# PEER expert gathers in an eight-core transformer block: rows of head pair 1 lent to the other heads

## What was changed

Head pair 1 becomes the lender. Its 2048 expert numbers (128 partitions, 16 choices) are spread to all partitions (`spread_lent`), and every other list, but for the first eight choices of pair 0, is searched in them (`search`, `borrow`). A number that is found is pushed beyond the table, so that the gather skips the row, and its own gate is set to 0; its softmax gate is instead put into a matrix for the lender's row (`ask`, `one_hot_rows`, `one_hot_places`, `lent_gates`). The lender's own repeats are dropped in the same way (`lend`). The 16 lender slots are multiplied with all 64 tokens, not one per partition: TensorE turns the u rows, ScalarE copies them back, TensorE takes the products, and the gelu of those times the summed gates is the matrix in place of the diagonal one (`lent_dots`, `lent_gelu`). They stand at slots 26, 28, ..., 56; VectorE takes no dot for them. Pairs 1 and 2 are routed before slot 0, pair 3 before slot 8. The dot writes its products to a scratch tile and no longer over u. There are three more row buffers, 12 in all, and the `gate_end` loads share the semaphores of the rows.

```diff
-ROUTE_BEFORE = [0, 4, 16, 32]
+ALONE = 8
+LENDER = 1
+LENT = TOPK * P
+EXPERTS = NK * NK
+ASKS = {1: 0, 0: TOPK, 2: TOPK + 8, 3: 2 * TOPK + 8}
+NASK = 3 * TOPK + 8
+LEND_AT = [26 + 2 * n for n in range(TOPK)]
+_own = iter([(hg, k) for hg in (0, 2, 3) for k in range(TOPK)])
+PLAN = [(LENDER, LEND_AT.index(s)) if s in LEND_AT else next(_own) for s in range(SLOTS)]
+IDX_MADE = [0, 2, LENDER, 3]
+ROUTE_REST = 8
+TURN_ASKS = 8
+HOT_N = 8
+HOT_CHUNKS = OWN // HOT_N
+G_AT = 12
+EXTRA = 3
...
+        SPOTS = RING + EXTRA
+
+        def spot(s):
+
+            n = s % SPOTS
+            return extra[n] if n < EXTRA else ring[(NCH + n - EXTRA) % RING]
...
+        def wait_spot(eng, s):
+
+            if EXTRA <= s < SPOTS:
+                wait_free(eng, NCH + s - EXTRA)
+            elif s >= SPOTS:
+                eng.wait_ge(v_used, s - SPOTS + 1)
+
+        def wait_rows(eng, s):
+            eng.wait_ge(rows_in[s % SPOTS], 16 * (s // SPOTS + 1))
...
+                hg, k = PLAN[s]
...
-                if s % 8 == 0:
-                    pool.wait_ge(idx_ready, s // 8 + 1)
-                wait_free(pool, at)
-                g.indirect_dma_start(out=ring[at % RING][:, :], out_offset=None, in_=a["experts"],
-                                     in_offset=bass.IndirectOffsetOnAxis(ap=idx[:, s:s + 1], axis=0),
-                                     ).then_inc(rows_in[s % RING], 16)
+                pool.wait_ge(idx_ready, 1 if hg == 0 and k < ALONE else IDX_MADE.index(hg) + 2)
+                wait_spot(pool, s)
+                at = bass.IndirectOffsetOnAxis(ap=idx[:, hg * TOPK + k:hg * TOPK + k + 1], axis=0)
+                if hg == 0 and k < ALONE:
+                    g.indirect_dma_start(out=spot(s)[:, :], out_offset=None, in_=a["experts"],
+                                         in_offset=at).then_inc(rows_in[s % SPOTS], 16)
+                else:
+                    g.indirect_dma_start(out=spot(s)[:, :], out_offset=None, in_=a["experts"], in_offset=at,
+                                         bounds_check=EXPERTS - 1, oob_is_err=False).then_inc(rows_in[s % SPOTS], 16)
...
+            for n in range(2):
+                act.wait_ge(lent_spread, n + 1)
+                f(lent[:, n * D:(n + 1) * D], banks2(4 * n, D), ACT.Copy).then_inc(lent_ready, 1)
+
+            def copy_lent_g(half):
+                act.wait_ge(lent_g_done, (half + 1) * HOT_CHUNKS // 2)
+                f(lent_g.rearrange("p r t -> p t r")[:, half * OWN // 2:(half + 1) * OWN // 2, :],
+                  bank(6 + half).rearrange("p (t r) -> p t r", r=TOPK), ACT.Copy).then_inc(lent_g_ready, 1)
+
+            def lent_gelu(n):
+                act.wait_ge(u_turned, n + 1)
+                if n >= 2:
+                    act.wait_ge(lent_dots_done, n - 1)
+                f(u_t[n % 2][:, :, :], banks2(6, D).rearrange("p (k e) -> p k e", e=P), ACT.Copy).then_inc(u_t_ready, 1)
+                act.wait_ge(lent_dots_done, n + 1)
+                if n >= 2:
+                    act.wait_ge(diag_ready, LEND_AT[n - 2] + 1)
+                f(gel_lent[n % 2][:, :], ps[:, 3, n % 2 * OWN:(n % 2 + 1) * OWN], ACT.Gelu).then_inc(gel_lent_ready, 1)
+            for hg in range(HG - 1):
+                gate_e(hg)
+            dots = 0
...
+                if s == ROUTE_REST:
+                    gate_e(HG - 1)
+                    act.wait_ge(asks_turned, 1)
+                    f(asks_t[:, :, :], ps[:, 3, 0:3 * OWN].rearrange("p (a t) -> p a t", a=3), ACT.Copy).then_inc(asks_t_ready, 1)
+                if s in LEND_AT:
+                    lent_gelu(LEND_AT.index(s))
+                else:
+                    dots += 1
+                    act.wait_ge(dot_ready, dots)
+                    f(gel[:, s:s + 1], dot[:, s:s + 1], ACT.Gelu).then_inc(gelu_ready, 1)
...
+            def spread_lent():
+
+                dve.wait_ge(ident_ready, 1)
+                ids = lent[:, LENT + ASKS[LENDER]:LENT + ASKS[LENDER] + TOPK]
+                v.tensor_tensor(lent_diag[:, :, :], ident[:, :].unsqueeze(1).to_broadcast([P, TOPK, P]),
+                                ids.unsqueeze(2).to_broadcast([P, TOPK, P]), ALU.mult).then_inc(lent_diag_ready, 1)
...
+            def search(hg, n):
+
+                dve.wait_ge(lent_ready, 2)
+                x = ASKS[hg]
+                for at in range(x, x + n, 8):
+                    step.add(v.max_index(found[:, at:at + 8], lent[:, LENT + at:LENT + at + 8], lent[:, 0:LENT + at + 8]))
+                step.sync()
+                return slice(x, x + n), lent[:, LENT + x:LENT + x + n]
+
+            def borrow(hg, n):
+
+                at, ids = search(hg, n)
+                step.add(v.tensor_scalar(not_lent[:, at], found[:, at], float(LENT), None, ALU.is_ge))
+                step.link(v.tensor_scalar(is_lent[:, at], found[:, at], float(LENT), None, ALU.is_lt))
+                cols = slice((hg + 1) * TOPK - n, (hg + 1) * TOPK)
+                v.scalar_tensor_tensor(out=idx[:, cols], in0=is_lent[:, at], scalar=float(EXPERTS), in1=ids,
+                                       op0=ALU.mult, op1=ALU.add).then_inc(idx_ready, 1)
+
+            def lend():
+
+                dve.wait_ge(lists_ready, 3)
+                at, ids = search(LENDER, TOPK)
+                step.link(v.tensor_tensor(is_lent[:, at], found[:, at], place[:, :], ALU.not_equal))
+                v.scalar_tensor_tensor(out=idx[:, LENDER * TOPK:(LENDER + 1) * TOPK], in0=is_lent[:, at], scalar=float(EXPERTS),
+                                       in1=ids, op0=ALU.mult, op1=ALU.add).then_inc(idx_ready, 1)
+
+            def ask():
+
+                dve.wait_ge(lists_ready, 3)
+                step.add(v.tensor_scalar(found_p[:, :], found[:, :], P - 1, None, ALU.bitwise_and))
+                step.add(v.tensor_scalar(found_r[:, :], found[:, :], P.bit_length() - 1, None, ALU.logical_shift_right))
+                for hg, x in ASKS.items():
+                    n = TOPK - ALONE if hg == 0 else TOPK
+                    step.add(v.tensor_copy(asks[:, 2, x:x + n], gate[:, hg, TOPK - n:TOPK]))
+                step.sync()
+                for hg, x in ASKS.items():
+                    n = TOPK - ALONE if hg == 0 else TOPK
+                    if hg != LENDER:
+                        step.add(v.tensor_tensor(gate[:, hg, TOPK - n:TOPK], gate[:, hg, TOPK - n:TOPK], not_lent[:, x:x + n], ALU.mult))
+                v.tensor_copy(asks[:, 0, 0:NASK], found_p[:, :]).then_inc(asks_ready, 1)
+                v.tensor_copy(asks[:, 1, 0:NASK], found_r[:, :]).then_inc(asks_ready, 1)
+                step.sync()
+
+            def one_hot_rows():
+
+                dve.wait_ge(asks_t_ready, 1)
+                step.link(v.tensor_tensor(hot_r[:, :, :], asks_t[:, 1, :].unsqueeze(2).to_broadcast([P, OWN, TOPK]),
+                                          alike("iota").unsqueeze(1).to_broadcast([P, OWN, TOPK]), ALU.is_equal))
+                v.tensor_tensor(hot_r[:, :, :], hot_r[:, :, :], asks_t[:, 2, :].unsqueeze(2).to_broadcast([P, OWN, TOPK]),
+                                ALU.mult).then_inc(hot_ready, 1)
+
+            def one_hot_places(c):
+
+                if c == 0:
+                    dve.wait_ge(lists_ready, 3)
+                if c >= 2:
+                    dve.wait_ge(lent_g_done, c - 1)
+                v.tensor_tensor(hot_p[c % 2][:, :, :],
+                                asks_t[:, 0, c * HOT_N:(c + 1) * HOT_N].unsqueeze(2).to_broadcast([P, HOT_N, P]),
+                                along[:, :].unsqueeze(1).to_broadcast([P, HOT_N, P]), ALU.is_equal).then_inc(hot_ready, 1)
+
...
             def expert_dot(s):
 
-                dve.wait_ge(rows_in[s % RING], 16 * (s // RING + 1))
-                u = ring[(NCH + s) % RING][:, 0:D]
-                v.scalar_tensor_tensor(out=u, in0=u, scalar=1.0, in1=hf_tok[:, :], op0=ALU.mult, op1=ALU.mult,
-                                       accum_out=dot[:, s:s + 1]).then_inc(dot_ready, 1)
+                wait_rows(dve, s)
+                dots = s - sum(at < s for at in LEND_AT)
+                if dots:
+                    dve.wait_ge(dot_ready, dots)
+                v.scalar_tensor_tensor(out=unused[:, :], in0=spot(s)[:, 0:D], scalar=1.0, in1=hf_tok[:, :], op0=ALU.mult,
+                                       op1=ALU.mult, accum_out=dot[:, s:s + 1]).then_inc(dot_ready, 1)
 
             def expert_weight(s):
 
-                dve.wait_ge(gelu_ready, s + 1)
                 if s >= 4:
                     dve.wait_ge(v_used, s - 3)
-                v.tensor_scalar(diag[s % 4][:, :], fold[:, 0:OWN], gel[:, s:s + 1], gate[:, s // TOPK, s % TOPK:s % TOPK + 1],
-                                ALU.mult, ALU.mult).then_inc(diag_ready, 1)
+                hg, k = PLAN[s]
+                if hg == LENDER:
+                    dve.wait_ge(gel_lent_ready, k + 1)
+                    dve.wait_ge(lent_g_ready, 2)
```

(188 more changed lines are left out.)

4 lines of the change are left out of this document (2 added, 2 removed).

## The program it belongs to

```python
D_MODEL, SEQ, PEER_HEADS, N_KEYS, PEER_TOPK = 1024, 512, 8, 128, 16     # N_EXPERTS = 128 * 128
def peer_ffn(h, peer_wq, peer_keys, peer_u, peer_v):
    ...
        q = (xc @ peer_wq).reshape(n_tok, PEER_HEADS, 2, PEER_HALF)
        s = jnp.einsum('thpc,pnc->thpn', q, peer_keys).astype(jnp.float32)
        s_top, i_top = lax.top_k(s, PEER_TOPK)
        cand = s_top[..., 0, :, None] + s_top[..., 1, None, :]
        cand_idx = i_top[..., 0, :, None] * N_KEYS + i_top[..., 1, None, :]
        best, pos = lax.top_k(cand.reshape(n_tok, PEER_HEADS, PEER_TOPK * PEER_TOPK), PEER_TOPK)
        experts = ...                       # the cand_idx at pos: 16 of 16384 experts per token and head
        g = jax.nn.softmax(best, axis=-1).astype(xc.dtype)
        u = peer_u[experts]
        v = peer_v[experts]
        a = jax.nn.gelu(jnp.einsum('thkd,td->thk', u, xc), approximate=False) * g
        return jnp.einsum('thk,thkd->td', a, v)
```

## Where the time went without the edit

| what | before |
|---|---|
| time, median of 3 runs | 389.19 us (389.11 to 389.77) |
| span of the profiled execution (core 5) | 390.4 us |
| busy: PE / DVE / ACT / POOL | 262.8 / 222.9 / 71.2 / 98.6 us |
| DMA | 126.95 MB, mean 325 GB/s |
| queue of the gathers (q0) | 9744 packets, 69.21 MB |
| chain that ended last, share of DMA of expert rows | 35% of the span |
| VectorE dot of one slot (L961), 128x1024 | 1233 ns, x64 |
| VectorE idle before those dots | 70.1 us, for DMA of expert rows |
| VectorE diagonal of one slot (L969) | 344 ns, x64 |
| first dot of a slot starts / last slot's gather is issued | 186.95 us / 352.4 us |

### Its profile

How to read it: one execution, slowest core, us unless ns; L and a number is a source line. 1 busy time by engine, 2 the same in 40 slices (tenths; PEclk the granted TensorE clock), 3 DMA queues, 4 the chain that set the end, 5 groups by cost and what they waited for, 6 DMA issues and landing times.

```text
span 390.4 us, 4182 instructions; the slowest of 8 cores (388.3 to 390.4 us)
## 1 busy us (share of the span) xinstructions
PE 262.8 (67%) x1546; PEld 135.2 (35%) x1546; DVE 222.9 (57%) x549; ACT 71.2 (18%) x179; POOL 98.6 (25%) x93
## 2 busy tenths in 40 slices
PE   1978798459889696996507661653607566665996
PEld 1567587326546655664101000110001011001654
DVE  0132657952681368285798469764698444444445
ACT  3132233211240103023411012000111000000102
POOL 0000001960001000046215440652315344442100
PEclk9998989869999988799658555866657555555999
DMA  7999999999999999999999999999999999999994
GB/s 193 315 323 340 337 333 335 339 335 332 322 335 326 343 337 336 331 345 322 334 333 340 338 323 350 328 340 331 336 336 335 335 337 336 336 334 332 334 306 153
DMA packets 18156, 126.95 MB, mean 325 GB/s; under 512 B 2052, under 2 KB 2438, under 8 KB 3160
## 3 DMA queue, kind: packets, MB, share of 16 engines
q0 software_dynamic: 9744, 69.21, 52.5%
q1 hardware_dynamic: 8208, 57.28, 44.3%
q10 hardware_dynamic: 184, 0.20, 0.2%
HBM read 126.42 MB, written 0.26 MB: 324 GB/s over the span
## 4 chain that ended last, share of the span: by engine, by line
DMA 52%; PE 29%; DVE 11%; issue 4%; ACT 2%; SPq 1%; POOL 0%; DVEq 0%
DMA ring<-in_experts,idx 35%; DMA ring<-in_ada_mix 6%; DMA ring<-in_gate_end 6%; PE ps L1150 6%; DMA ring<-in_ada_rows 5%; PE ps L1082 4%; PE ps L1337 4%; PE ps L1138 2%; PE ps L1234 1%; PE ps L1036 1%; PE ps L1158 1%; PE ps L1203 1%; DVE rot_a L771 1%; PE ps L1247 1%; DVE ring L961 1%
## 5 line engine op out<-in xcount | busy, mean ns | idle before, releaser
L1337 PE MATMUL ps<-ring,diag 128*64 128x512 f32 x256 | 100.9, 899 | 86.0 <-DVE diag L969 85.8
L961 DVE SCALAR_TENSOR_TENSOR ring<-ring,hf_tok 128x1024 f32<-128x1024 f32 x64 | 78.8, 1233 | 70.1 <-DMA ring<-in_experts,idx 70.0
L500 POOL DMA_INDIRECT ring<-in_experts,idx x64 | 72.3, 1129 | 159.2 <-PE ps L1337 98.8
L1337 PEld LDWEIGHTS ps<-ring,diag 128*64 128x64 f32 x256 | 18.0, 179 | 160.6 <-DVE diag L969 156.0
L650 ACT ACTIVATE gel<-dot 128x1 f32<-128x1 f32 x64 | 13.0, 203 | 150.0 <-DVE ring L961 150.0
L703 DVE SCALAR_TENSOR_TENSOR ring<-ring,silu_row 128x1024 f32<-128x1024 f32 x28 | 33.1, 1222 | 8.5 <-DMA ring<-in_ada_rows 8.5
L969 DVE TENSOR_SCALAR diag<-fold,gel,gate 128x64 f32<-128x64 f32 x64 | 22.0, 344 | 1.4 <-ACT gel L650 1.4
L1082 PE MATMUL ps<-w_kva,x_t 128*128 128x192 f32 x96 | 19.8, 362 | 2.2 <-DVE w_kva L722 2.2
L1082 PEld LDWEIGHTS ps<-w_kva,x_t 128*128 128x128 f32 x96 | 17.9, 214 | 4.7 <-issue 3.3
L1150 PE MATMUL ps<-ring,h_own 128*64 128x256 f32 x128 | 15.4, 385 | 0.0
L1150 PE MATMUL ps<-ring,hfd 128*64 128x256 f32 x128 | 15.0, 388 | 0.0
(11 more groups left out here) (242 smaller groups left out, 357.8 us busy)
## 6 DMA issues: line engine op xcount, KB each, us to landing
ring<-in_ada_rows SPq DMA_DIRECT2D x14, 1024.0 KB, 29.5
ring<-in_ada_mix SPq DMA_DIRECT2D x8, 1024.0 KB, 26.2
ring<-in_w_gate SPq DMA_DIRECT2D x8, 1024.0 KB, 29.5
ring<-in_wq SPq DMA_DIRECT2D x8, 1024.0 KB, 21.6
ring<-in_w_poolx SPq DMA_DIRECT2D x4, 1024.0 KB, 17.1
ring<-in_w_out SPq DMA_DIRECT2D x4, 1024.0 KB, 14.4
x_t<-in_x_t SPq DMA_DIRECT2D x3, 1024.0 KB, 20.8
ring<-in_uqk SPq DMA_DIRECT2D x2, 1024.0 KB, 32.7
```

The lines of the kernel that those rows point to most:

```text
L500: g.indirect_dma_start(out=ring[at % RING][:, :], out_offset=None, in_=a["experts"], in_offset=bass.IndirectOffsetOnAxis(ap=idx[:, s:s + 1 ...
L961: v.scalar_tensor_tensor(out=u, in0=u, scalar=1.0, in1=hf_tok[:, :], op0=ALU.mult, op1=ALU.mult, accum_out=dot[:, s:s + 1]).then_inc(dot_r ...
L1337: ins = mm(ps[half * OWN:(half + 1) * OWN, 2, :], diag[s % 4][:, :], rows[:, half * D // 2:(half + 1) * D // 2], start=(s == 0), stop=(s = ...
```

## Timing with the edit

New time over old: 1.209, so slower.

The changed kernel takes 471.07 us, median of 4 runs (468.71 to 473.71), against 389.24 us (389.11 to 389.77). The ratio is 1.209, with a 95% interval of 1.205 to 1.213. The profiled execution spans 470.3 us on core 4. Some executions have one die at a lower granted clock and last longer: the ratios and the times of the experiments leave them out, and the lines shown are from cores of a die without it.

The account below looks back on a forecast made before the run. It took DMA as the bound before, and serial VectorE and TensorE work after: slot 26 near 310 us, pairs 120 to reach 430, last slots about 20, end 6. Sum 455, taken as 450 us, range 422 to 472.

Parts of the forecast that it names:

- two stages of serial work: Slots 12 to 19, some 6 us a slot between VectorE and TensorE; from slot 26, lender pairs at 7.5 us likely.
- The gain: Gathers skip 9% of the rows, about 18 us of bytes.
- The start of the slots: First dot moves from 187 to about 213 us through earlier routing and searches of about 2.3 us; 16 us of idle DMA.
- the stop of VectorE at slot 8: At slot 8 routing, four searches and the rest hold VectorE some 22 us, from 226 to 248.
- The gate matrices: Slots 12 to 19: VectorE and TensorE (2 us beside the slot's 1.1 to 1.9) wait for each other, some 6 us a slot.
- the start of slot 26: Slot 26 starts near 310 us, where gathers alone would give about 275.
- The lender pairs: From slot 26, each pair runs through TensorE in order: 6.9 us at best, 7.5 likely; sixteen pairs take 120 us.
- The sum: Whole kernel: the terms sum to 455 us, taken as 450 because some stalls may overlap less badly than counted.
- The terms from slot 26 to the end: Sixteen pairs 120 us, last seven slots, warming products and final rows about 20, the end 6.

## Review

### Why the prediction was right

The forecast was 450 us (422 to 472), slower; 471 was measured, at the upper end of that range. It reasoned that the DMA no longer sets the end, that two stages of serial work do, and gave each a price. The mechanism was right; one of the two prices was too low.

**Main cause, right.** The time is longer because the work that the lending adds stands in line between the slots, on TensorE and VectorE, and stops the gathers that were the limit before. With the stage that makes the gate matrices at slots 12 to 19 left out, the kernel took 427 us and not 471. With the turned rows, copies and products of the lender slots left out, it took 428. With both out it took 397, beside 392 for the kernel before on the same chip. What is left there, 5 us by one execution of each, is the gain of the skipped rows, 19 us by a run that priced them, less about 24 us. Of these the windows show 18 us as a DMA idle for want of a buffer while VectorE routes and searches and works off what has gathered; the other 6 were not pinned down.

**The gain, right in size and in its fate.** The forecast took 760 skipped rows of 8192 and 18 us; 881 rows were skipped. In the kernel before, with 1024 rows skipped and nothing else, 22.4 us came off, so 881 are worth 19. In the changed kernel they are worth none: with all rows loaded again it took 471.4 us against 471.1. The gathers wait for the engines and not the engines for them: VectorE's dots were idle for rows for 0.1 us in all, where they had waited 70 us before.

**The start of the slots, right within 6 us.** The forecast put the first dot at 213 us, and the stop of VectorE at slot 8 from 226 to 248, with 16 us of idle DMA. The trace has the first dot at 210.1, the stop from 221.0 to 242.3 and 16.0 us of idle DMA on the slowest core, 15.9 to 19.7 over the eight. A search through 2,056 to 2,104 numbers was priced at 2.3 us by the slope between lists of 128 and 256, and took 2.29 to 2.34. The Trainium skill, Vector Engine (DVE) Microarchitecture Reference, section 3.9, says why a straight line through two list lengths serves: the instruction streams the whole list past eight needles held one to a slice. The trace agrees, with 2.31 us for 2072 numbers against 0.42 for 256. One thing was not in the forecast: after the stop VectorE waited another 3.8 us for a gelu that stood in ScalarE's queue behind the copy of the turned lists and a table load.

**The gate matrices, the term that was mis-sized.** The forecast saw that VectorE and TensorE take turns at slots 12 to 19 and said about 6 us a slot; the trace shows 8.2 in six of the eight, that is 1.9 for the slot's product, 3.6 for eight matrices and 2.7 of waiting for VectorE. It had priced the eight matrices at 2 us, which is their cost at full clock (1.96 where a trace has it). The granted clock was 0.50 in this stage, half speed. The eight slots together took 60.6 us and not 48. With the one-hot places moved behind the slot's dot, so that TensorE no longer waits, a slot took 5.4 us at half clock and the kernel 453.

How the start of slot 26 came to 327.5 us and not 310 needs two more terms. From the end of the stop of VectorE to slot 26 the forecast left 62 us and the trace has 85: 12.6 more in the matrices, 3.8 in the wait for the gelu, and some 7 in the slots between, which the forecast did not price one by one. Against that the stop ended 5.7 us early.

The Trainium skill, TensorE: Matmul & The Clock Gate, Part 1, says that the array runs at 1.2 GHz when it has been idle and at 2.4 GHz when busy. The clock of 0.50 beside a wait of 2.7 us in each slot of 8.2 does not speak against that; the run without the wait does, as told below.

**The lender pairs, right.** A pair is a lender slot and the ordinary slot behind it. It was put at 6.9 us at best and 7.5 likely, with 2.2 for the two slots' products at full clock, cited from a row that shows only half clock (the trace has 1.94). The trace has 6.7 at full clock and 7.2 in the mean of the first fourteen (332.28 to 433.70 us for the products), because the clock fell to half in three of them. That the loads do not set this pace is shown by its constancy: the sixteen copies spanned 110 to 114 us on the eight cores of the changed kernel, the same with the stage ahead left out, only some 45 us earlier, and the same with all rows loaded. With the places moved it was 105.7 us on a core whose granted clock was 1.00 in this stretch and 115.8 on one with 0.90.

**The sum, and some luck.** The terms of the forecast add up to 456 us; it gave 455 and then took 450, hoping for overlap. The terms from slot 26 to the end are 146 us, and the trace has 143, so all of the overshoot lies before slot 26. With the eight matrices at half clock the sum would have been about 469, an estimate from 1.6 us more in each of eight slots. That 471 still lay inside the range owes something to luck: with the 85 us between stop and slot 26 as measured, and the stop and the last stretch as forecast, the same sum gives 479.

### What to carry to other kernels

Work put between the steps of a loop that is bound by DMA is free only while the in-order engines stay faster than the transfers and the buffers outlast their longest stop; add up one step of each queue, handoffs included, before counting the bytes saved. Where two engines feed each other twice in a step, put the part that waits longest last in its queue: moving one line here gave 17 us. Take TensorE's clock in such a stage as a term of its own: here it was half with the waits and, for most of the stage, half without them.

### What the runs showed of the hardware

Skipped rows stay in the queue as packets and cost little: with one row in eight skipped in the kernel before, 1024 in all, the time fell by 22.4 of the 24.9 us that their bytes are worth at 336 GB/s.

The clock was granted at half in a stretch where TensorE had no wait at all. With the places moved, core 0 had full clock for 8 us and then half for 22, busy throughout:

```profile
262.00:270.00 8.00, 8.00 (x57) 5.60 (x56) 6.93 (x12) 0.61 (x3) 4.19 (x4) 1.00 0.97 334
273.00:295.00 22.00, 22.00 (x82) 15.41 (x82) 10.94 (x17) 1.68 (x5) 6.63 (x6) 0.50 0.77 253
```

In this stretch the matrices are products of 16 columns behind a weight load each, at 3.60 us for sixteen against 1.96 at full clock. The same work ran in the stretch of 8 us before; on the four cores of this die two to four of the eight sets of matrices ran at full clock before it fell. The pairs of lender slots in the changed kernel, with TensorE busy 80 of 106 us, kept 0.92. So busy time alone did not hold the clock here; what did was not tested.
